# State-space states from rounded parts and remainders of B and the scaled input

## What was changed

The scaled input is made first, in Y, from the turned x in PSUM. ScalarE rounds it into XTEH and B into BKH, and VectorE makes the remainders XTEL and BKL, which lie in the last tiles of SL and SH. Each state is then three products (BKH XTEH, BKH XTEL, BKL XTEH) in place of one in float32. The order changes on both engines: ScalarE makes XTEH and BKH ahead of the copies XD, and VectorE makes the remainders and XDT after the weight remainder that used to follow them. The chunk products wait for BKL.

```diff
@@ -112,13 +112,13 @@
 
 ROUND = {
     "scalar": {
-        "conv_begun": 4, "conv_tanh": 4, "x_copied": 1, "b_copied": 1, "decay_exp": 1, "z_tanh": 2,
+        "conv_begun": 4, "conv_tanh": 4, "x_copied": 1, "b_copied": 1, "xte_hi": 1, "decay_exp": 1, "z_tanh": 2,
         "ssm_squares": 4, "ssm_scaled_act": 2, "ssm_hi": 2,
         "gla_exp": 1, "gla_kt_copied": 1, "gla_r_tanh": 2, "gla_squares": 4, "gla_hi": 2,
         "att_p": 4, "att_pt_a": 4, "att_hi": 2,
     },
     "vector": {
-        "conv_const": 1, "group_const": 1, "group_norm": 1, "da_hi_masked": 1, "xdt_ready": 1, "xte_ready": 1, "cb_masked": 1,
+        "conv_const": 1, "group_const": 1, "group_norm": 1, "da_hi_masked": 1, "xdt_ready": 1, "xte_ready": 1, "xte_lo": 1, "b_lo": 1, "cb_masked": 1,
         "m_ready": 1, "conv_done": 4, "ssm_chain": 13, "ssm_y": 4, "ssm_scaled": 2, "ssm_lo": 2,
         "gla_t": 2, "gla_qh": 1, "gla_qt": 1, "gla_kh": 1, "gla_a_masked": 1, "gla_chain": 7, "gla_var": 1,
         "gla_o_ready": 4, "gla_lo": 2,
@@ -232,12 +232,12 @@
         DAH = sb("DAH", [P, TT * HS], F32R, prep)
         prep.close()
         XDT = sb("XDT", [P, TT, 256], F32, w)
-        XTE = sb("XTE", [P, TT, 256], F32, w)
+        XTEH = sb("XTEH", [P, TT, 256], F32R, w)
         prep = ExitStack()
         un = sb("un", [P, KT, T], F32, prep)
         prep.close()
         XD = sb("XD", [P, TT, 256], F32, w)
-        BK = sb("BK", [P, TT, P], F32, w)
+        BKH = sb("BKH", [P, TT, P], F32R, w)
         prep = ExitStack()
         MSL = sb("MSL", [P, 2 * T], F32R, prep)
         prep.close()
@@ -340,6 +340,9 @@
 
         HID0, GATE0, RES0 = 2, 1, 2
 
+        BKL = SH[:, 2 * NG - 1, :].rearrange("p (j c) -> p j c", j=TT)
+        XTEL = SL[:, 2 * NG - 2:2 * NG, :].rearrange("p f (j c) -> p (f j) c", c=256)
+
         def update(c):
 
             bank, k = c % 2, c // 2 % 2
@@ -711,23 +714,25 @@
                 inc(ins, "seg_done")
 
             def ssm_cb_u(g):
-                pe.wait_ge(sems["b_copied"], after("b_copied", g))
+                pe.wait_ge(sems["b_lo"], after("b_lo", g))
                 for c in range(NCH):
                     ins = mm(I2[half(c), (c // 2) * CH:(c // 2 + 1) * CH], BT[:, c * CH:(c + 1) * CH],
                              CT[:, c * CH:(c + 1) * CH], start=True, stop=True)
                 inc(ins, "cb_done")
-                pe.wait_ge(sems["xte_ready"], after("xte_ready", g))
+                pe.wait_ge(sems["xte_lo"], after("xte_lo", g))
                 pe.wait_ge(sems["xdt_ready"], after("xdt_ready", g))
                 pe.wait_ge(sems["x_copied"], after("x_copied", g))
-                for c in range(4):
-                    ins = mm(update(c), BK[half(c), c // 2, :], XTE[half(c), c // 2, :],
-                             start=True, stop=True)
-                inc(ins, "u_done")
+
+                def states(first, end):
+                    for which, (B, X) in enumerate(((BKH, XTEH), (BKH, XTEL), (BKL, XTEH))):
+                        for c in range(first, end):
+                            ins = mm(update(c), B[half(c), c // 2, :], X[half(c), c // 2, :],
+                                     start=which == 0 and c % 4 < 2, stop=which == 2, skip_group_check=True)
+                    inc(ins, "u_done")
+
+                states(0, 4)
                 pe.wait_ge(sems["decay_exp"], after("decay_exp", g))
-                for c in range(4, 7):
-                    ins = mm(update(c), BK[half(c), c // 2, :], XTE[half(c), c // 2, :],
-                             start=True, stop=True)
-                inc(ins, "u_done")
+                states(4, 7)
 
             def ssm_intra():
 
@@ -1186,7 +1191,10 @@
                 hi(n + 3)
 
             def ssm_copy_exp(g, n=None):
-                act.wait_ge(sems["xb_turned"], after("xb_turned", g))
+                act.wait_ge(sems["xte_ready"], after("xte_ready", g))
+                act.wait_ge(sems["u_done"], last("u_done", g - 1))
+                inc(nc.scalar.copy(XTEH[:], Y[:]), "xte_hi")
+                inc(nc.scalar.copy(BKH[:].rearrange("p j c -> p (j c)"), I2[:]), "b_copied")
                 act.wait_ge(sems["ssm_y"], last("ssm_y", g - 1))
                 act.wait_ge(sems["group_norm"], after("group_norm", g))
                 for rr in range(HPG):
@@ -1194,8 +1202,6 @@
                             I01[:].rearrange("p (j c) -> p j c", j=TT)[:, :, rr * CH:(rr + 1) * CH], ACT.Copy,
                             scale=ggrp[:, 2 + rr:3 + rr])
                 inc(ins, "x_copied")
-                act.wait_ge(sems["u_done"], last("u_done", g - 1))
-                inc(nc.scalar.copy(BK[:].rearrange("p j c -> p (j c)"), I2[:]), "b_copied")
                 if n is not None:
                     hi(n)
                 act.wait_ge(sems["seg_done"], after("seg_done", g))
@@ -1779,9 +1785,18 @@
                 return ap.rearrange("p (q c) -> p q c", c=CH)
 
             def ssm_x(g):
+                dve.wait_ge(sems["xb_turned"], after("xb_turned", g))
+                dve.wait_ge(sems["ssm_turned"], last("ssm_turned", g - 1))
+                inc(V.tensor_tensor(heads(Y[:].rearrange("p j c -> p (j c)")), heads(I01[:]), rows(2), ALU.mult),
+                    "xte_ready")
+
+            def ssm_x_rest(g):
+                dve.wait_ge(sems["xte_hi"], after("xte_hi", g))
+                inc(V.tensor_tensor(XTEL, Y[:], XTEH[:].bitcast(F32), ALU.subtract), "xte_lo")
+                dve.wait_ge(sems["b_copied"], after("b_copied", g))
+                inc(V.tensor_tensor(BKL, I2[:].rearrange("p (j c) -> p j c", j=TT), BKH[:].bitcast(F32), ALU.subtract),
+                    "b_lo")
                 dve.wait_ge(sems["x_copied"], after("x_copied", g))
-                inc(V.tensor_tensor(XTE[:].rearrange("p j (r c) -> p (j r) c", c=CH), heads(I01[:]), rows(2),
-                                    ALU.mult), "xte_ready")
                 dve.wait_ge(sems["intra_done"], last("intra_done", g - 1))
                 inc(V.tensor_tensor(XDT[:].rearrange("p j (r c) -> p (j r) c", c=CH), heads(I01[:]), rows(1),
                                     ALU.mult), "xdt_ready")
@@ -1917,6 +1932,8 @@
                     if t == 0:
                         ssm_x(inner)
                     lo(n + t + 3)
+                    if t == 0:
+                        ssm_x_rest(inner)
                     if t == 1:
                         ssm_m(inner)
                         ssm_chain(inner)
@@ -1943,6 +1960,7 @@
             group_norm(g)
             lo(n + 3)
             ssm_x(g)
+            ssm_x_rest(g)
             ssm_m(g)
             ssm_chain(g)
             lo(n + 4)
```

## The computation

```python
def _ssd(xh, bm, cm, dt, a):
    def step(state, inp):                       # one chunk of 64 frames
        xc, bc, cc, dtc, dac = inp
        cum = jnp.cumsum(dac, axis=1)
        ...
        xdt = xc * dtc[..., None]
        y = jnp.einsum('btsg,btsgr,bsgrp->btgrp', cb, decay, xdt)
        y = y + jnp.einsum('btgn,bgrpn->btgrp', cc, state) * jnp.exp(cum)[..., None]
        to_end = jnp.exp(cum[:, -1:] - cum)
        state = jnp.exp(cum[:, -1])[..., None, None] * state \
              + jnp.einsum('bsgn,bsgrp->bgrpn', bc, xdt * to_end[..., None])
        return state, y
```

## The kernel as it stood

| | before |
|---|---|
| time, median of 3 runs | 1823.86 us (1822.73 to 1823.91) |
| the profiled execution's own time | 1823.76 us |
| its span, first to last instruction | 1822.0 us |
| TensorE busy (PE) | 1803.0 us, 99% |
| weight load busy (PEld) | 1511.9 us, 83% |
| VectorE busy (DVE) | 954.4 us, 52% |
| ScalarE busy (ACT) | 625.3 us, 34% |
| mean granted TensorE clock | 0.997 |
| chain that ended last, TensorE's share | 95% |

### Its profile

One profiled execution on the slowest core, in us unless ns is written; L12 is line 12 of the kernel. 1 busy time (PEld: TensorE's weight loads), 2 busy tenths in 40 slices (PEclk: granted clock), 3 DMA queues, 4 the chain that ended last, 5 costly groups with the idle time before them and its releaser, 6 DMA issues.

```text
span 1822.0 us, 26380 instructions
## 1 busy us (share of the span) xinstructions
PE 1803.0 (99%) x9920; PEld 1511.9 (83%) x9920; DVE 954.4 (52%) x1361; ACT 625.3 (34%) x990; POOL 106.7 (6%) x102
## 2 busy tenths in 40 slices
PE   8999999999999999999999999999999999999998
PEld 7888888887888888888988888887888888888886
DVE  5444443379888888632544445555334544444333
ACT  4232322234444444332333244443222322223221
POOL 2111100001001100000000000000000011111000
PEclk9999999999999999999999999999999999999999
DMA  5322323321222222232222222222223223223331
GB/s 168 104 93 94 102 93 105 112 94 58 69 69 69 80 70 70 80 105 92 93 82 70 84 89 82 90 84 77 93 95 101 93 92 104 92 96 100 104 104 70
DMA packets 48076, 164.97 MB, mean 91 GB/s; under 512 B 5600, under 2 KB 7008, under 8 KB 48016
## 3 DMA queue, kind: packets, MB, share of 16 engines
q1 hardware_dynamic: 44160, 158.10, 26.4%
q10 hardware_dynamic: 3856, 6.03, 1.0%
HBM read 162.01 MB, written 2.10 MB: 90 GB/s over the span
## 4 chain that ended last, share of the span: by engine, by line
PE 95%; DVE 3%; issue 1%; ACT 0%; DMA 0%; SPq 0%; POOL 0%; DVEq 0%; ACTq 0%; POOLq 0%
PE G L526 49%; PE I L526 15%; PE G L570 12%; PE G L544 7%; PE I L934 1%; PE I L968 1%; PE I L944 1%; PE G L795 1%; PE I L737 1%; PE I L745 1%; PE I L755 1%; PE I L698 0%; PE I L904 0%; PE I L908 0%; PE I L723 0%
## 5 line engine op out<-in xcount | busy, mean ns | idle before, releaser
L1525 DVE TENSOR_TENSOR WL<-RAW,WH 128x1024 fp32r<-128x1024 f32 x297 | 373.4, 1260 | 297.9 <-ACT WH L1064 289.3
L1064 ACT CAST WH<-RAW 128x1024 fp32r<-128x1024 f32 x297 | 310.1, 1049 | 223.3 <-PE I L526 126.5
L526 PE MATMUL G<-UH,WH 128*128 128x512 f32 x680 | 168.3, 389 | 1.8 <-DVE WL L1525 1.8
L526 PE MATMUL G<-UL,WH 128*128 128x512 f32 x680 | 167.9, 389 | 0.0
L526 PE MATMUL G<-UH,WL 128*128 128x512 f32 x680 | 167.9, 389 | 0.0
L526 PEld LDWEIGHTS G<-UH,WH 128*128 128x128 f32 x680 | 127.4, 188 | 28.6 <-issue 2.2
L526 PEld LDWEIGHTS G<-UL,WH 128*128 128x128 f32 x680 | 127.6, 188 | 26.5
L526 PEld LDWEIGHTS G<-UH,WL 128*128 128x128 f32 x680 | 127.6, 188 | 26.5
L526 PE MATMUL G<-NH,WH 128*128 128x512 f32 x448 | 114.2, 397 | 0.0
L526 PE MATMUL G<-NL,WH 128*128 128x512 f32 x448 | 110.7, 389 | 0.0
L526 PE MATMUL G<-NH,WL 128*128 128x512 f32 x448 | 110.6, 389 | 0.0
(11 more groups left out here) (320 smaller groups left out, 2568.2 us busy)
## 6 DMA issues: line engine op xcount, KB each, us to landing
RAW<-in_slabs SPq DMA_DIRECT2D x297, 512.0 KB, 3.5
h<-in_x SPq DMA_DIRECT2D x8, 256.0 KB, 6.1
bias<-in_rel ACTq DMA_DIRECT2D x16, 128.0 KB, 3.3
bias<-in_rel ACTq DMA_DIRECT2D x16, 112.0 KB, 2.7
out_y<-h ACTq DMA_DIRECT2D x7, 256.0 KB, 2.1
out_y<-h ACTq DMA_DIRECT2D x2, 128.0 KB, 1.8
cst<-in_cst SPq DMA_DIRECT2D x1, 168.0 KB, 3.8
ut<-in_wgk SPq DMA_DIRECT2D x3, 32.0 KB, 6.9
```

Of the source, the lines that this page charges most:

```text
L526: ins = mm(dst, W[:, n.slot, (k - k0) * P:(k - k0 + 1) * P], R[:, k, :], start=begin and which == 0 and k == k0, stop=end and which == 2 a ...
L1064: nc.scalar.copy(WH[:, n.slot, :], RAW[:, n.slot, :]).then_inc(split_hi, 1)
L1525: V.tensor_tensor(WL[:, n.slot, :], RAW[:, n.slot, :], WH[:, n.slot, :].bitcast(F32), ALU.subtract).then_inc(split_lo, 1)
```

## Measured

New time over old: 1.0248, so slower.

| | before | after |
|---|---|---|
| time, median | 1823.88 us (1822.73 to 1824.03, 4 runs) | 1868.53 us (1867.67 to 1869.02, 4 runs) |
| span of the profiled execution | 1822.0 us | 1867.3 us |
| TensorE busy | 1803.0 us, 99% | 1817.8 us, 97% |
| mean granted TensorE clock | 0.997 | 0.985 |

The change makes the kernel slower: ratio 1.0248, 95% interval 1.0235 to 1.0260, +44.7 us. Inserted lines move the numbers: L716 is now L719, L526 is L529, the states (L723, L728) are all L729, the weight cast L1064 is L1069 and the weight remainder L1525 is L1531.

What follows compares the result with a forecast made beforehand. TensorE, busy 99% of the span, was taken as the bound, so its waits are paid in full: seven rounds x 4.8 = +34 us, less 4 for shorter products, plus about 1 for the later chain, +31: 1855 us, range 1845 to 1864.

Steps and rivals of the forecast that it cites:

- The wait: Loop's state-space rounds: TensorE waits 4.2 us for BKL, then 0.6 us for XDT; 4.8 us a round, +34 us over seven.
- The products: States: 21 one-pass products take 1.4 us if row halves overlap, against 1.92 us; 0.5 us saved in each of eight groups.
- The later chain: Chain of states later in the round: about 1 us added to the sum.
- The last group: Group after the loop: no weight remainder in between, so no wait there.
- The step that failed: TensorE after the wait in each loop round: chunk products 0.6 us, then the 21 state products 1.4 us.

## Review

### Why the direction was right and the time was missed

The forecast was 1855 us, 1845 to 1864; the kernel took 1868.53 us, from 1823.88.

The main cause, shown by two runs: the changed program puts VectorE's new remainders behind a weight remainder whose ScalarE cast comes only after the rounding of Y and B and the D-scaled copies. TensorE waits 3.9 us for the remainder of B in each of the seven loop rounds (5.3 us in the first), and a third run shows that the wait also drops its clock to 1.2 GHz, worth 13.9 us. With the remainders moved ahead of that weight remainder and nothing else changed, the kernel took 1827.56 us; with only the cast moved ahead, 1828.76 us.

- **The wait.** Predicted was that VectorE would idle for the cast, that the remainder of B would be ready 4.2 us after TensorE arrives, and that VectorE's product XDT would hold the states for 0.6 us more: 4.8 us a round. Measured were 3.92 us and 0.57 us: 4.5 us a round. The mechanism was right, and its size within 0.3 us. The prediction added up the durations of single operations, but in the trace neighbouring ones overlap: XTEL started 1.15 us after the weight remainder, where 1.26 us was counted.
- **The products.** Predicted was that 21 one-pass products take 1.4 us where seven float32 products took 1.92 us. At full clock they take 1.6 us, so 0.3 us is saved a group and not 0.5. The saving is real, but eight groups give only 8 x 0.32 = 2.6 us, not 4.
- **The later chain.** About 1 us was set aside for waits on the chain of states later in the round. They came to 0.7 us in all after the change, against 0.5 us before: nothing to speak of.
- **The last group.** No wait was forecast for the group that runs after the loop, and the trace shows none for the remainder of B; XDT holds its states by 0.2 us. At full clock its 16 chunk products take 0.69 us and its states 1.6 us.
- **The step that failed.** The sum counted TensorE's time after the wait at the rate that it had before, "0.6 us of chunk products" and "I take 1.4", and put nothing for the products behind them. In all seven loop rounds the granted clock was 0.50 to 0.55 during the states; in one of them, read closely, these took 2.82 us instead of 1.6, and the eight weight products after them 2.99 us instead of 1.96. With the wait as long as before but filled by multiplications that are thrown away, the clock stayed at 1.00 and the kernel took 1854.60 us. So the clock is worth 1868.53 - 1854.60 = 13.9 us. The rest, 1854.60 - 1823.85 = 30.8 us, is the waits less the saving, against +31 us in the forecast's sum. That these agree so closely is partly luck: the wait (by 0.3 us a round) and the later chain (by 0.8 us) were set too high, which cancels the saving set too high by 1.4 us and 1.4 us of longer wait in the first round that was not foreseen. The term for the clock was missing, and without it the time came out too low.

The Trainium skill's page "TensorE: Matmul & The Clock Gate", section "HAM oscillation — how this bites in real kernels", describes a kernel in which every burst of products starts throttled because the wait ahead of it repeats. The trace agrees in the main: a repeated wait of 3.9 us, and the lower clock during the states in seven rounds of seven, though in two of these rounds the first products behind the wait still ran at full rate (0.69 us).

What is left with VectorE's remainders moved ahead, 1827.56 - 1823.85 = 3.7 us, is about what two waits less the saving make up: 0.7 us for XDT in each of seven rounds, 1.3 us for the remainder of B in the first, less the 2.6 us that the shorter products save. With the cast moved ahead 4.9 us is left, of which the same sum (0.7 us in each round, 0.9 us in the first) gives 3.2; the rest stays open. Taking the wait for XDT off the states, which don't read it, wasn't tried.

### What to carry to other kernels

When work that another engine waits for is split over two engines, walk each engine's program in order and look for an operation between the two halves that itself waits for the partner: here one weight remainder, with its cast placed late, turned 3 us, by which VectorE's product was ready early, into a wait of nearly 4 us. When TensorE gains a repeated wait of several microseconds, price the slower clock behind it too; here that was 2.0 us a round, on top of 4.4 us (30.8/7) for the wait less the saving. A wait that can't be removed can be filled with multiplications into a free bank whose results are thrown away, which gave back 13.9 of 44.7 us here.

### What the runs showed of the hardware

- A wait of 3.9 us (5.3 us in the first round) brought the granted clock from 1.00 to 0.50 in each of seven rounds, but not always at the same moment. In the fifth round the chunk products right behind the wait took 1.12 us, and the eight weight products after the states 2.99 us. In the second round the chunk products still ran at full rate, in 0.69 us, and the weight products took 3.58 us at 0.50. With the remainders moved ahead of the weight remainder TensorE sat idle for only 0.62 us in such a round, and there the clock stayed at 1.00. The second round's two rows (start, us, engine, line, op, tiles; then a stretch, its length, PE, PEld, DVE, ACT, POOL, clock, DMA share, GB/s):

```profile
490.85 0.69 PE L719 MATMUL I<-CT,BT 128*64 128x64 f32 x16 [3.86 <-DVE SH L1797]
...
494.85:498.43 3.58, 3.58 (x9) 2.81 (x9) 3.48 (x6) 0.57 (x1) 0.00 (x0) 0.50 0.36 100
```

- Sixty-four rows of the array at a time, 21 one-pass products of 256 columns took 1.60 us, 76 ns each, with consecutive ones on different halves of the rows. One-pass products of 256 columns on all 128 rows start every 0.96/8 = 0.12 us elsewhere in the trace after the change (eight from 610.42, the next eight from 611.38). So the products of the two row halves overlap in part.
